# A PEER expert stage with V sums over four blocks of experts and 160 instead of 144 tokens by gathered rows

## The chip, the cores and the metric

The kernel runs on one core of a Trainium2 chip, as one launch. The metric is the time on the device in microseconds (us), lower is better; the median of three runs is given. A profile of one more execution stands beside them. The engines are called PE (TensorE), with PEld for its weight loads, DVE (VectorE), ACT (ScalarE), POOL (GpSimd) and SP (SyncE, which issues transfers here).

## The reference, cut to what matters

One layer of a hybrid decoder for 520 tokens (512 of a prompt with 16 learned ones ahead, whose rows are handled earlier, and 8 sampled ones). The change lies in its last part, a mixture of 128 x 128 = 16384 single-neuron experts. Each token has 8 heads; each head picks its best 16 experts by two sets of 128 keys:

```python
q = (x @ lp['peer_wq']).reshape(N, PEER_HEADS, 2, PEER_DHALF)
s = jnp.einsum('nhcd,ckd->nhck', q, lp['peer_subkeys']).astype(F32)
v1, i1 = lax.top_k(s[:, :, 0], PEER_TOPK)
v2, i2 = lax.top_k(s[:, :, 1], PEER_TOPK)
...
idx = e1 * N_KEYS + e2
gate = jax.nn.softmax(sc, axis=-1)
...
hid = jnp.einsum('td,thkd->thk', xb, u_tab[ib]).astype(F32)
hid = jax.nn.gelu(hid, approximate=False) * gb
return jnp.einsum('thk,thkd->td', hid.astype(xb.dtype), v_tab[ib])
```

`peer_u` and `peer_v` are tables of 16384 rows of 1024 floats (4 KB a row, 64 MB a table).

## The kernel before

Everything up to the expert mixer (projections, RWKV, attention, merge) is not touched. Four stages follow, each a block in which every engine runs its own list of instructions, tied together by semaphores.

**pick** (`peer_choose`, from L2073) computes queries and scores and finds the 16 best of each head (`top16`, DVE). It also computes hidden values (U·x) of some blocks of experts ahead of time, as fp32r matmuls in three terms (L2181). **spread** (`peer_spread`, from L2454) turns the picks into a dense gate matrix M of 128 x 128 experts by DT tokens: per iteration of four tokens DVE writes one-hot tiles A (L2596) and B (L2599), PE multiplies them (L2540), ACT and DMAs store the result to the DRAM tensors scratch_gates and scratch_last. Beside that PE computes hidden values of 12 more blocks in fp32 (L2528); SP and POOL issue the DMAs.

**experts** (`peer_experts`, from L2604) has two paths.

The *dense path* takes DT = 376 tokens. All 128 blocks of 128 experts are gone through in 64 pairs (class `Pair`). For a pair, U (1 MB) is loaded by SP, turned by PE (`turn`, L2741, through PSUM tile pU), split into a high part UH (ACT, `cut_u`, L2809) and a rest UL (DVE, `rest_u`, L2922). `product_u` (L2753) makes 48 matmuls: UH·xh, UH·xl, UL·xh for 8 slices of D and two blocks. ACT applies gelu (L2825), DVE multiplies with M (`gate`, L2930), ACT and POOL split G into GH and GL (`cut_g`, L2831; `rest_g`, L2885). V (1 MB) is split by ACT (`cut_v`, L2815) and POOL (`rest_v`, L2889) into VH and VL. `product_v` (L2766) makes, for each of the 8 slices of D, a group of 6 matmuls into one of three PSUM banks pV: VH·GH, VH·GL and VL·GH of two blocks. DVE adds each group to acc (`add`, L2934). 20 of the 64 pairs are "early" (off >= 4 and off % 3 == 1): their hidden values were computed in the two stages before and stored in scratch_hidden, so only 376 KB are loaded for them, and they are neither turned nor multiplied by U.

The *row path* takes the other 144 tokens. For 128 tokens with 128 picks each, POOL gathers 128 rows of U per pick (`gather`, L2895, an indirect DMA of 512 KB, 128 rows of 4 KB), and DVE (`use_row`) multiplies the tile with x, held in the PSUM tile pX, and sums along the row (L2942). A "wide" unit packs 16 tokens with 8 heads each into 128 partitions and takes 16 picks; its x and its sums are SBUF tiles (xw, yw) and not PSUM. In the second half of the stage (from body TURN on) the same picks are gathered from V, multiplied by gelu(hidden) times gate and added up (L2953). The rows land in SLOTS = 10 buffers; a gather waits until the row ten before has been used (semaphore `spent`).

The order is written out by hand. Body m of 62 has product_v and adds of pair p = m, product_u, gelu and gate of pair q = m + 1 and turns of pair r = m + 2. `schedule` runs two bodies straight and then two loops of five passes over PERIOD = 6 bodies, on PE, ACT and SP alike; POOL and DVE have all bodies written out. `share` gives how many rows a body uses: 6, 8 or none when the next pair is early, before scaling to K = 144 per half. Up to three rows stand before each gate, the rest after the adds, and in a body whose q is early none stands before a gate. POOL's body is rest_v, two rest_g, then the gathers for the rows that the next body uses ten later. SP's `load` issues U, M (two DMAs) and V in this order, each behind its wait for the buffer; V's is for VL of the pair before (L2727).

**store** (`store_rows`, from L2992) turns acc into rows and stores them, 112, 112, 112 and 40 tokens of the dense path, then the 128 and the 16.

Of the kernel before, what the change touches and what calls it, by code (L numbers as in the profile page):

```python
# [30 lines left out]
WIDE = 16  # L31
DT = TQ - SPARSE - WIDE
UNITS = [(0, 125), (125, 125), (250, 126), (DT, SPARSE)]
SLOTS = 10
# [2009 lines left out]
SPREAD = [(0, 120), (120, 120), (240, 104), (344, 32)]  # L2044
# [34 lines left out]
def peer_choose(nc, c, xn, eT, rows_of, gate_of, hscr, ahead):  # L2079
# [9 lines left out]
    units = lambda h: UN if h < PH else 1  # L2089
    with Stage(nc, "pick") as s:  # L2090
# [20 lines left out]
        Sw = s.sb("Sw", [P, 2, KEYS])  # L2111
        q16 = s.sb("q16", [P, 2, PH, WIDE])
        bestw = s.sb("bestw", [P, 1, TOPK])
        exw = s.sb("exw", [P, 1, 3, TOPK])
        zw = s.sb("zw", [P, 1])
# [48 lines left out]
        def _(pe):  # L2164
# [42 lines left out]
            def score_wide():  # L2207
                for e in range(2):
                    last = nc.tensor.matmul(pS[0:w, 2 * UN + e, :], q16[:, e, :, :].rearrange("p h t -> p (h t)"), kT[:, e, :],
                                            start=True, stop=True)  # L2210
                last.then_inc(scored, 1)
# [28 lines left out]
        def _(act):  # L2240
# [20 lines left out]
            def query(h, e):  # L2261
                q = 2 * h + e
                for a in range(2):
                    act.wait_ge(done, 2 * q + a + 1)
                    if h:
                        act.wait_ge(scored, h)
                    if a:
                        sc(nc)(q16[:, e, h, :], acc[:, 1, h2 - WIDE:h2], ACT.Copy)
                    sc(nc)(qT[:, e, a * h2:a * h2 + h2], acc[:, a, 0:h2], ACT.Copy).then_inc(queried, 1)
# [3 lines left out]
            def score(h):  # L2273
# [3 lines left out]
                if h == PH - 1:  # L2277
                    act.wait_ge(scored, PH + 1)
                    sc(nc)(Sw[:, :, :], pS[0:w, 2 * UN:2 * UN + 2, :], ACT.Copy).then_inc(copied, 1)
# [85 lines left out]
        def _(dve):  # L2365
# [40 lines left out]
            for h in range(PH + 1):  # L2406
# [8 lines left out]
                for js in ((0, 1), (2, 3)) if h < PH else ((0,),):  # L2415
# [7 lines left out]
                for e in range(2):  # L2423
# [6 lines left out]
            nc.vector.tensor_tensor(exw[:, :, 2, :], bestw[:, :, :], bestw[:, :, 0:1].to_broadcast([w, 1, TOPK]),  # L2430
# [14 lines left out]
            wide = slice(PH * TOPK, PH * TOPK + TOPK)  # L2445
            chain(nc.vector.tensor_reduce(zw[:, :], exw[:, :, 2, :], AX.X, ALU.add))
            chain(nc.vector.reciprocal(zw[:, :], zw[:, :]))
            nc.vector.tensor_scalar(gate_of[:, wide], exw[:, 0, 2, :], zw[:, 0:1], None, ALU.mult)
            chain(nc.vector.scalar_tensor_tensor(out=idf[:, 0:TOPK], in0=exw[:, 0, 0, :], scalar=float(KEYS), in1=exw[:, 0, 1, :],
                                                 op0=ALU.mult, op1=ALU.add))  # L2450
            nc.vector.tensor_copy(rows_of[:, wide], idf[:, 0:TOPK])


def peer_spread(nc, ins, c, xn, eT, mscr, mlast, hscr):  # L2454
# [8 lines left out]
    with Stage(nc, "spread") as s:  # L2463
# [11 lines left out]
        first, second, done, out = (s.sem(n) for n in ("first", "second", "done", "out"))  # L2475
# [15 lines left out]
        def _(pool):  # L2491
# [10 lines left out]
            table(1)  # L2502
            for n in range(NB):
# [3 lines left out]
            for b in range(2):  # L2507
                pool.wait_ge(kept[b], 16 * (NB // 2))

# [94 lines left out]
def peer_experts(nc, ins, c, xn, xh, xl, mscr, mlast, acc, ys, xw, yw, rows_of, gate_of, spare, hid, hscr):  # L2604
# [4 lines left out]
    ND = KD  # L2609
    PERIOD = 6  # L2610
    TURN = 2 + 5 * PERIOD
    KS = PH * TOPK
    K = KS + TOPK
    assert NB == 2 + 10 * PERIOD and EARLY == 2 * 20
    uv = ins["peer_u"][0].rearrange("(a b) d -> a b d", b=KEYS)
    vv = ins["peer_v"][0].rearrange("(a b) d -> a b d", b=KEYS)
    with Stage(nc, "experts") as s:
        U = [s.sb(f"U{b}", [P, 2, D]) for b in range(2)]
        V = [s.sb(f"V{b}", [P, 2, D]) for b in range(2)]
# [3 lines left out]
        VH = [s.sb(f"VH{b}", [P, 2, D], F32R) for b in range(2)]  # L2623
        VL = [s.sb(f"VL{b}", [P, 2, D], F32R) for b in range(2)]
        G = [s.sb(f"G{e}", [P, DT]) for e in range(2)]
        GH = [s.sb(f"GH{b}", [P, 2, DT], F32R) for b in range(2)]
        GL = [s.sb(f"GL{b}", [P, 2, DT], F32R) for b in range(2)]
# [5 lines left out]
        bank = lambda q, n: pV[(ND * q.off + n) % 3]  # L2633
        u_in, v_in, m_in = ([s.sem(f"{n}{b}") for b in range(2)] for n in ("u_in", "v_in", "m_in"))
# [11 lines left out]
        class Pair:  # L2646


            def __init__(self, off, i=None):
                self.off, self.i, self.b = off, i, off % 2  # L2650
# [11 lines left out]
            def ucount(self, per, n):  # L2662

                assert not self.early
                return self.at(per * self.nth + n, per * (PERIOD - 2))
# [5 lines left out]
            def blocks(self):  # L2671

                if self.early:
                    return bass.ds(self.at(2 * self.nth, 2 * 2), 2)
                return bass.ds(self.at(EARLY + 2 * self.nth, 2 * (PERIOD - 2)), 2)

# [9 lines left out]
        def schedule(eng, first, body, tail, between=None):  # L2686

            first()
            for m in range(2):
                body(Pair(m), Pair(m + 1), Pair(m + 2))  # L2690
            for lo, hi in ((0, 5), (5, 10)):
                with eng.Fori(lo, hi) as i:
                    for off in range(2, 2 + PERIOD):
                        body(Pair(off, i), Pair(off + 1, i), Pair(off + 2, i))
                if lo == 0 and between:
                    between()
            tail()

        def share(n):

            return 0 if n == TURN or Pair(n + 1).early else 8 if Pair(n + 2).early else 6

# [5 lines left out]
        def load(sp, q):  # L2708
# [10 lines left out]
            else:  # L2719
# [437 lines left out]
```

## Time and profile before

| what | before |
|---|---|
| median of three runs | 2377.03 us (2370.88 to 2378.16) |
| profiled execution, its own time | 2376.16 us |
| its span, first to last instruction | 2375.1 us |
| mean granted clock of TensorE | 0.944 |
| PE busy | 2175.3 us (92%) |
| PEld busy | 2020.8 us (85%) |
| DVE busy | 1664.8 us (70%) |
| POOL busy | 933.6 us (39%) |
| ACT busy | 835.2 us (35%) |
| moved by DMA | 447.91 MB, mean 189 GB/s |

Busy time is an average over all stages, so it tells little about one of them; the windows of single stages tell which engine sets the pace there. Matmuls are pipelined: a row's duration is longer than the distance to the next one. "PEclk" is the clock that TensorE was granted, 1.00 being full speed. The expert stage runs from about 1333 to 2358 us, spread from 1132, pick from about 890.

### The profile page before, as it was taken

To read this page: it belongs to the slowest core of one execution; us is meant where nothing else is said; L and a number is where in the kernel's file an instruction comes from. 1 tells how busy PE (TensorE), PEld (TensorE's weight loads), DVE (VectorE), ACT (ScalarE), POOL (GpSimd) and SP (SyncE) were. 2 spreads that over 40 slices of the span, in tenths; PEclk is the share of its full clock that TensorE was granted. 3 is DMA by queue.
4 is the path that set the end of the run, shared out by engine and by line. 5 is a ranking of instruction groups with operands and counts; after the bars stand their busy time and mean duration, and the time that the engine had idled before them with its cause. 6 is when DMAs were issued, how large, how long until landed. Compare 5 with 4: busy or idle time off the path is not lost. (4 is left out here: it accounts for less than half of the span.)

```text
span 2375.1 us, 45072 instructions
## 1 busy us (share of the span) xinstructions
PE 2175.3 (92%) x17132; PEld 2020.8 (85%) x17132; DVE 1664.8 (70%) x3402; ACT 835.2 (35%) x1500; POOL 933.6 (39%) x726
## 2 busy tenths in 40 slices
PE   8998988988788969998899699999999999999998
PEld 8897977756657969997787499999999999999997
DVE  6554745467745446997898177787787688888885
ACT  4223322144223233433677233333333333333321
POOL 3000000001220024665000367677777477777762
PEclk9999999979677989999899899999999999999999
DMA  4230012242855313222179978888887588888871
GB/s 145 76 95 16 5 40 77 64 121 84 306 174 176 103 37 109 91 80 95 64 199 232 325 259 309 301 307 317 293 306 296 198 306 323 342 303 323 338 271 37
DMA packets 257243, 447.91 MB, mean 189 GB/s; under 512 B 81632, under 2 KB 182427, under 8 KB 242108
## 3 DMA queue, kind: packets, MB, share of 16 engines
q1 hardware_dynamic: 206494, 265.81, 34.6%
q0 software_dynamic: 50176, 179.28, 20.0%
q8 instruction: 102, 1.67, 0.3%
q10 hardware_dynamic: 414, 0.69, 0.1%
q14 instruction: 57, 0.47, 0.1%
HBM read 401.22 MB, written 44.50 MB: 188 GB/s over the span
## 5 line engine op out<-in xcount | busy, mean ns | idle before, releaser
L2889 POOL TENSOR_TENSOR experts_VL<-experts_V,experts_VH 128x2048 fp32r<-128x2048 f32 x64 | 297.4, 4647 | 224.8 <-ACT experts_VH L2815 224.5
L2766 PE MATMUL experts_pV<-experts_GH,experts_VH 128*128 128x376 f32 x1024 | 360.3, 352 | 9.7 <-DVE keep_xT L2934 8.7
L2766 PE MATMUL experts_pV<-experts_GH,experts_VL 128*128 128x376 f32 x1024 | 344.0, 336 | 0.0
L2766 PE MATMUL experts_pV<-experts_GL,experts_VH 128*128 128x376 f32 x1024 | 342.9, 335 | 0.0
L2934 DVE TENSOR_TENSOR keep_xT<-experts_pV,keep_xT 128x376 f32<-128x376 f32 x512 | 273.3, 544 | 70.9 <-PE experts_pV L2766 70.7
L2753 PE MATMUL experts_pH<-keep_xl,experts_UH 128*128 128x376 f32 x704 | 236.6, 336 | 0.0
L2753 PE MATMUL experts_pH<-keep_xh,experts_UL 128*128 128x376 f32 x704 | 236.5, 336 | 0.0
L2753 PE MATMUL experts_pH<-keep_xh,experts_UH 128*128 128x376 f32 x704 | 236.2, 335 | 0.0
L2809 ACT ACTIVATE experts_UH<-experts_pU 128x512 fp32r<-128x512 f32 x176 | 105.1, 597 | 322.5 <-PE experts_pU L2741 322.5
L2766 PEld LDWEIGHTS experts_pV<-experts_GH,experts_VH 128*128 128x128 f32 x1024 | 195.1, 191 | 15.5 <-DVE keep_xT L2934 15.3
L2766 PEld LDWEIGHTS experts_pV<-experts_GL,experts_VH 128*128 128x128 f32 x1024 | 195.2, 191 | 0.0
L2766 PEld LDWEIGHTS experts_pV<-experts_GH,experts_VL 128*128 128x128 f32 x1024 | 194.3, 190 | 0.0
L2922 DVE TENSOR_TENSOR experts_UL<-experts_pU,experts_UH 128x512 fp32r<-128x512 f32 x176 | 121.3, 689 | 88.5 <-ACT experts_UH L2809 88.5
L2825 ACT ACTIVATE experts_pH<-experts_pH 128x376 f32<-128x376 f32 x88 | 41.2, 468 | 306.1 <-PE experts_pH L2753 306.1
L2885 POOL TENSOR_TENSOR experts_GL<-experts_G,experts_GH 128x376 fp32r<-128x376 f32 x128 | 130.9, 1044 | 6.8 <-ACT experts_GH L2831 6.8
L2753 PEld LDWEIGHTS experts_pH<-keep_xh,experts_UH 128*128 128x128 f32 x704 | 133.4, 189 | 0.0
L2753 PEld LDWEIGHTS experts_pH<-keep_xl,experts_UH 128*128 128x128 f32 x704 | 133.3, 189 | 0.0
L2753 PEld LDWEIGHTS experts_pH<-keep_xh,experts_UL 128*128 128x128 f32 x704 | 133.1, 189 | 0.0
L2741 PE MATMUL experts_pU<-keep_ident,experts_U 128*128 128x128 f32 x704 | 110.9, 281 | 21.6 <-DVE experts_UL L2922 19.5
L2311 POOL TENSOR_TENSOR pick_wl<-ahead_w,pick_wh 128x1024 fp32r<-128x1024 f32 x16 | 38.7, 2417 | 227.4 <-ACT pick_wh L2259 227.4
L1015 POOL IOTA later_dist<- 128x528 f32 x1 | 0.6, 571 | 319.2 <-POOLq L73 319.2
L2815 ACT ACTIVATE experts_VH<-experts_V 128x2048 fp32r<-128x2048 f32 x64 | 122.1, 1908 | 0.0
(520 smaller groups left out, 5695.0 us busy)
## 6 DMA issues: line engine op xcount, KB each, us to landing
experts_V<-in_peer_v SPq DMA_DIRECT2D x64, 1024.0 KB, 6.3
experts_U<-in_peer_u SPq DMA_DIRECT2D x44, 1024.0 KB, 8.7
experts_M<-scratch_gates SPq DMA_DIRECT2D x64, 344.0 KB, 3.1
keep_K<-in_cache_k SPq DMA_DIRECT2D x64, 256.0 KB, 4.6
keep_V<-in_cache_v POOLq DMA_DIRECT2D x64, 256.0 KB, 4.2
scratch_gates<-spread_M SPq DMA_DIRECT2D x2, 7680.0 KB, 36.7
ahead_U<-in_peer_u SPq DMA_DIRECT2D x24, 512.0 KB, 4.0
front_w<-in_w_in SPq DMA_DIRECT2D x22, 512.0 KB, 3.9
```

The lines of the kernel that those rows point to most:

```text
L1015: nc.gpsimd.iota(dist[:, :], pattern=[[-1, NP_]], base=META + 3 * P, channel_multiplier=1, allow_small_or_imprecise_dtypes=True).then_inc( ...
L2311: nc.gpsimd.tensor_tensor(wl[q % 2][:, :, :], wt[q % 2][:, :, :], wh[q % 2][:, :, :].bitcast(F32), ALU.subtract).then_inc(wlow, 1)
L2741: last = nc.tensor.transpose(pU[:, k, :], U[q.b][:, e, (4 * a + k) * P:(4 * a + k + 1) * P], c["ident"][:, :])
L2753: last = nc.tensor.matmul(pH[e][:, 0:DT], u[e][:, k, :], x[:, k, :], start=(k == 0 and n == 0), stop=(k == KD - 1 and n == 2))
L2766: last = nc.tensor.matmul(bank(q, n)[:, 0:DT], l, r, start=(t == 0), stop=(t == 5))
L2809: sc(nc)(UH[e][:, 4 * a:4 * a + 4, :], pU[:, :, :], ACT.Copy).then_inc(u_hi, 1)
L2815: sc(nc)(VH[q.b][:, :, :], V[q.b][:, :, :], ACT.Copy).then_inc(v_hi, 1)
L2825: sc(nc)(pH[e][:, 0:DT], pH[e][:, 0:DT], ACT.Gelu).then_inc(gelued, 1)
L2885: nc.gpsimd.tensor_tensor(GL[q.b][:, e, :], G[e][:, :], GH[q.b][:, e, :].bitcast(F32), ALU.subtract).then_inc(g_lo, 1)
L2889: nc.gpsimd.tensor_tensor(VL[q.b][:, :, :], V[q.b][:, :, :], VH[q.b][:, :, :].bitcast(F32), ALU.subtract).then_inc(v_lo, 1)
L2922: nc.vector.tensor_tensor(UL[e][:, 4 * a:4 * a + 4, :], pU[:, :, :], UH[e][:, 4 * a:4 * a + 4, :].bitcast(F32), ALU.subtract).then_inc(u_l ...
L2934: nc.vector.tensor_tensor(acc[:, n, 0:DT], bank(q, n)[:, 0:DT], acc[:, n, 0:DT], ALU.add).then_inc(added, 1)
```

## The change

- DT is 360 instead of 376; a second wide unit of 16 tokens goes by rows (WIDES = 2), so K = 160 rows a half, 320 gathers in all. SLOTS is 8. pick chooses for two wide units, spread has 90 iterations instead of 94, store has three tiles of 120, the 128 and two of 16.
- V sums go over four blocks: a `Step` takes half of D (4 slices) for two pairs, 12 matmuls a group, 4 groups a body, on two PSUM banks, so 256 adds instead of 512. V is loaded in half rows of 2 KB (two DMAs of 512 KB a body), three buffers, by ACT behind gelu(q, 0); VL overwrites V. GH and GL have four buffers. Body m has product_u, gelu and gate of pair m + 2 and turns of pair m + 3.
- pU has two banks, so a turn waits for the UL of two turns before.
- PE and SP loop five times over 12 bodies; ACT is written out in full.
- Rows: 5, 6 or 3 a body before scaling; up to two before each gate and one after each add.
- U of the first pair is loaded in the spread stage, by POOL's queue, into a tile u_first.

```diff
-WIDE = 16
-DT = TQ - SPARSE - WIDE
-UNITS = [(0, 125), (125, 125), (250, 126), (DT, SPARSE)]
-SLOTS = 10
+WIDE, WIDES = 16, 2
+DT = TQ - SPARSE - WIDES * WIDE
+UNITS = [(0, 120), (120, 120), (240, 120), (DT, SPARSE)]
+SLOTS = 8
...
-SPREAD = [(0, 120), (120, 120), (240, 104), (344, 32)]
+SPREAD = [(0, 120), (120, 120), (240, 88), (328, 32)]
...
-                for js in ((0, 1), (2, 3)) if h < PH else ((0,),):
+                for js in ((0, 1), (2, 3)) if h < PH else ((0, 1),):
...
             table(0)
             table(1)
+            pool.dma_start(u_first[:, :, :], uv[:, EARLY:EARLY + 2, :]).then_inc(ahead, 16)
...
-    PERIOD = 6
-    TURN = 2 + 5 * PERIOD
+    PERIOD = 12
+    EACH = PERIOD * 2 // 3
+    HALF = KD // 2
+    TURN = 31
     KS = PH * TOPK
-    K = KS + TOPK
+    K = KS + WIDES * TOPK
...
-        U = [s.sb(f"U{b}", [P, 2, D]) for b in range(2)]
-        V = [s.sb(f"V{b}", [P, 2, D]) for b in range(2)]
+        U = [u_first, s.sb("U1", [P, 2, D])]
+        V = [s.sb(f"V{b}", [P, 4, D // 2]) for b in range(3)]
...
+        VH = [s.sb(f"VH{b}", [P, 4, D // 2], F32R) for b in range(3)]
+        VL = [s.over(f"VL{b}", [P, 4, D // 2], F32R, f"V{b}", s) for b in range(3)]
...
-        pU = s.ps("pU", [P, 4, P])
+        pU = s.ps("pU", [P, 2, 4, P])
...
-        pV = [s.ps(f"pV{a}", [P, 512]) for a in range(3)]
+        pV = [s.ps(f"pV{a}", [P, 512]) for a in range(2)]
...
-            return 0 if n == TURN or Pair(n + 1).early else 8 if Pair(n + 2).early else 6
+        def steps(eng, body):
+            body(Step(0), Pair(2), Pair(3))
+            with eng.Fori(0, 5) as i:
+                for off in range(1, 1 + PERIOD):
+                    body(Step(off, i), Pair(off + 2, i), Pair(off + 3, i))
+            body(Step(NB - 1), Pair(NB + 1), None)
...
+            return 0 if n == TURN else 3 if Pair(n + 2).early else 6 if n + 3 < NQ and Pair(n + 3).early else 5
...
-            if q.after(2):
-                sp.wait_ge(v_lo, q.count(1, -1))
-            sp.dma_start(V[k][:, :, :], vv[:, at, :]).then_inc(v_in[k], 16)
+
+        def load_v(act, u):
+            k, half = u.b, slice(u.half * (D // 2), (u.half + 1) * (D // 2))
+            if u.off >= 3:
+                act.wait_ge(summed, u.count(4, -8))
+            for n, q in enumerate(u.pairs):
+                act.dma_start(V[k][:, 2 * n:2 * n + 2, :], vv[:, q.blocks(), half]).then_inc(v_in[k], 16)
...
-            if q.uafter(1) or st >= 1:
-                pe.wait_ge(u_lo, q.ucount(4, st))
+            if q.uafter(1) or st >= 2:
+                pe.wait_ge(u_lo, q.ucount(4, st - 1))
...
+        def product_v(pe, m, i):
+            if i == 0:
+                pe.wait_ge(v_lo, m.count(1, 1))
+                if m.half == 0:
+                    pe.wait_ge(g_lo, m.count(2, 4))
...
+            pe.wait_ge(added, m.count(4, i + 1))
+            terms = [(v[m.b][:, 2 * n + e, i * P:(i + 1) * P], g[q.g][:, e, :]) for n, q in enumerate(m.pairs)
+                     for e in range(2) for v, g in ((VH, GH), (VH, GL), (VL, GH))]
             for t, (l, r) in enumerate(terms):
-                last = nc.tensor.matmul(bank(q, n)[:, 0:DT], l, r, start=(t == 0), stop=(t == 5))
+                last = nc.tensor.matmul(pV[i % 2][:, 0:DT], l, r, start=(t == 0), stop=(t + 1 == len(terms)))
...
+            def body(m, q, r):
+                gelu(act, q, 0)
+                load_v(act, Step(m + 2))
                 if q.early:
-                    gelu(act, q, 0)
                     gelu(act, q, 1)
                     cut_u(act, r, 0)
-                    cut_v(act, q)
+                    cut_v(act, m + 1)
                     cut_g(act, q, 0)
...
             for m in range(NB):
-                all_of(Pair(m + 1))
+                rest_v(pool, m + 1)
+                for e in range(2):
+                    rest_g(pool, Pair(m + 2), e)
                 for n in range(until(m) + SLOTS, min(2 * K, until(m + 1) + SLOTS)):
                     gather(pool, n)
...
-            x, y = (pX, pX) if n % K < KS else (xw, yw)
+            x = y = pX if n % K < KS else wide[(n % K - KS) // TOPK]
...
                 for e in range(2):
-                    for one in range(0 if q.early else 3):
+                    for one in range(0 if q.early else 2):
                         if mine:
                             use_row(dve, mine.pop(0))
                     gate(dve, q, e)
-                for n in range(ND):
-                    if n % 2 == 0 and not r.early:
-                        rest_u(dve, r, n // 2)
-                    add(dve, p, n)
-                    if mine and n < ND - 2:
+                for i in range(HALF):
+                    if r and not r.early:
+                        rest_u(dve, r, i)
+                    add(dve, m, i)
+                    if mine:
                         use_row(dve, mine.pop(0))
...
-STORED = [(0, 112), (112, 112), (224, 112), (336, DT - 336)] + [(DT, SPARSE), (DT + SPARSE, WIDE)]
+STORED = [(0, 120), (120, 120), (240, 120)] + [(DT, SPARSE)] + [(DT + SPARSE + n * WIDE, WIDE) for n in range(WIDES)]
```

## Rows read from the trace of the kernel before

**Rows 1.** Windows of experts: us, busy PE, PEld, DVE, ACT, POOL, PEclk, DMA share, GB/s.
```profile
1400.00:1800.00 400.00, 400.00 (x2428) 395.40 (x2426) 317.30 (x577) 137.35 (x205) 285.85 (x198) 1.00 0.83 308
1800.00:1870.00 70.00, 62.70 (x352) 60.86 (x351) 53.06 (x77) 18.93 (x29) 45.57 (x31) 0.93 0.73 273
1870.00:2280.00 410.00, 406.01 (x2439) 396.56 (x2439) 342.85 (x474) 137.16 (x206) 296.95 (x209) 1.00 0.82 308
2280.00:2331.00 51.00, 42.70 (x236) 41.63 (x235) 44.97 (x48) 14.80 (x22) 29.27 (x15) 0.90 0.47 177
```

**Rows 2.** Waits of PE in the expert stage: us in total, times, longest.
```profile
PE experts_pU L2741 <- DVE experts_UL L2922: 19.5, 9, 4.5
...
PE experts_pX L2773 <- PEq L73: 7.2, 1, 7.2
```

**Rows 3.** Costliest groups of the page: busy us, mean ns | idle before, releaser.
```profile
L2889 POOL TENSOR_TENSOR experts_VL<-experts_V,experts_VH 128x2048 fp32r<-128x2048 f32 x64 | 297.4, 4647 | 224.8 <-ACT experts_VH L2815 224.5
L2766 PE MATMUL experts_pV<-experts_GH,experts_VH 128*128 128x376 f32 x1024 | 360.3, 352 | 9.7 <-DVE keep_xT L2934 8.7
...
L2934 DVE TENSOR_TENSOR keep_xT<-experts_pV,keep_xT 128x376 f32<-128x376 f32 x512 | 273.3, 544 | 70.9 <-PE experts_pV L2766 70.7
L2753 PE MATMUL experts_pH<-keep_xl,experts_UH 128*128 128x376 f32 x704 | 236.6, 336 | 0.0
...
L2922 DVE TENSOR_TENSOR experts_UL<-experts_pU,experts_UH 128x512 fp32r<-128x512 f32 x176 | 121.3, 689 | 88.5 <-ACT experts_UH L2809 88.5
```

**Rows 4.** Windows of matmuls alone: L2753 (376 columns), then L2195 (260).
```profile
1430.10:1438.20 8.10, 8.10 (x48) 8.01 (x47) 1.00 0.67 264
...
919.20:930.60 11.40, 11.35 (x96) 11.40 (x96) 1.00 0.55 155
```

**Rows 5.** Timeline of POOL and DVE at wide rows: start, duration in us.
```profile
1813.79 5.46 POOL L2889 TENSOR_TENSOR experts_VL<-experts_V,experts_VH 128x2048 fp32r<-128x2048 f32 x1 [4.01 <-ACT experts_VH L2815]
...
1813.58 1.22 DVE L2942 SCALAR_TENSOR_TENSOR experts_row<-experts_row,keep_xw 128x1024 f32<-128x1024 f32 x1
...
1814.73 5.61 DVE L2942 SCALAR_TENSOR_TENSOR experts_row<-experts_row,keep_xw 128x1024 f32<-128x1024 f32 x1
```

**Rows 6.** Groups of DVE by form, 1800 to 1870, then 2276 to 2331.
```profile
L2942 DVE SCALAR_TENSOR_TENSOR experts_row<-experts_row,keep_xw 128x1024 f32<-128x1024 f32 x10 | 21.3, 2174 | 0.0
...
L2953 DVE SCALAR_TENSOR_TENSOR keep_yw<-keep_xn,keep_yw 128x1024 f32<-128x1024 f32 x6 | 13.8, 2306 | 0.3
```

**Rows 7.** Timeline of ACT's queue at the start of the span.
```profile
2.37 0.37 ACTq L482 DMA_DIRECT2D front_rows<-in_rw_mu  x1
```

**Rows 8.** Timeline of PE at the start of the expert stage.
```profile
1339.17 0.66 PE L2741 MATMUL experts_pU<-keep_ident,experts_U 128*128 128x128 f32 x4 [2.08 <-DMA experts_U<-in_peer_u]
1341.24 1.11 PE L2741 MATMUL experts_pU<-keep_ident,experts_U 128*128 128x128 f32 x4 [1.41 <-DVE experts_UL L2922]
```

**Rows 9.** Timeline of DVE: a search of the wide unit; an iteration of spread.
```profile
1120.42 0.42 DVE L2376 FIND_INDEX8 pick_ci<-pick_bestw,pick_cand 128x8 uint32<-128x256 f32 x1
...
1296.32 0.69 DVE L2596 TENSOR_TENSOR spread_A<-keep_eT,keep_iota 128x512 f32<-128x512 f32 x1
...
1297.95 0.69 DVE L2596 TENSOR_TENSOR spread_A<-keep_eT,keep_iota 128x512 f32<-128x512 f32 x1
```

**Rows 10.** Groups of PE, 890 to 1132 (pick), then 1140 to 1300 (spread).
```profile
L2181 PE MATMUL pick_pH<-pick_xh,pick_UH 128*128 128x376 f32 x191 | 67.9, 355 | 8.3 <-POOL pick_UL L2316 8.3
...
L2528 PE MATMUL spread_pH<-keep_xn,spread_UT 128*128 128x376 f32 x192 | 75.2, 484 | 0.0
```

**Rows 11.** Timeline of PE where its loop jumps back.
```profile
1490.95 0.41 PE L2766 MATMUL experts_pV<-experts_GH,experts_VH 128*128 128x376 f32 x1
1491.21 0.33 PE L2766 MATMUL experts_pV<-experts_GL,experts_VH 128*128 128x376 f32 x1
```

**Rows 12.** DMA view of 1400 to 1800: a queue's packets; an issue's us to landing.
```profile
q8 instruction: 5, 0.08, 0.1%
...
experts_row<-in_peer_u,keep_rows_of POOLq DMA_INDIRECT x71, 8.8
```

More of the change, by code:

```diff
@@ L2474, in peer_spread @@
         pH = [s.ps(f"pH{b}", [P, 512]) for b in range(2)]
-        first, second, done, out = (s.sem(n) for n in ("first", "second", "done", "out"))
+        first, second, done, out, ahead = (s.sem(n) for n in ("first", "second", "done", "out", "ahead"))
         u_turned, cut, hidden, cleared = (s.sem(n) for n in ("u_turned", "cut", "hidden", "cleared"))
@@ L2684, in before, with __init__, count @@
                 return Pair(self.off - n, self.i)
[L2686 to L2697, printed above, removed]
+        class Step:
+            def __init__(self, off, i=None):
+                self.off, self.i, self.b, self.half = off, i, off % 3, off % 2
+                self.pairs = [Pair(off - self.half + n, i) for n in range(2)]
+            def count(self, per, n):
+                m = per * self.off + n
+                return m if self.i is None else self.i * (per * PERIOD) + m
+        def steps(eng, body):
[4 more added lines that the diff above has]
+            body(Step(NB - 1), Pair(NB + 1), None)
         def share(n):
-            return 0 if n == TURN or Pair(n + 1).early else 8 if Pair(n + 2).early else 6
+            return 0 if n == TURN else 3 if Pair(n + 2).early else 6 if n + 3 < NQ and Pair(n + 3).early else 5
         def until(n):
@@ L2718, in load @@
                 sp.dma_start(U[k][:, :, 0:DT], hscr[:, at, :]).then_inc(u_in[k], 16)
-            else:
+            elif q.i is not None or q.off:
                 sp.dma_start(U[k][:, :, :], uv[:, at, :]).then_inc(u_in[k], 16)
@@ L2748, in product_u @@
                     pe.wait_ge(x_lo, KD)
+                if not q.after(1):
+                    pe.wait_ge(x_rows, 3 + e)
                 if q.after(1):
@@ L2850, in first @@
-                cut_g(act, Pair(0), 1)
-                for st in range(4):
-                    cut_u(act, Pair(1), st)
-            def body(p, q, r):
+                for n in range(WIDES):
+                    for b in range(2):
+                        act.wait_ge(x_turned, 2 * n + b + 2)
+                        sc(nc)(wide[n][:, b * 512:(b + 1) * 512], turn_bank[n][b][:, :], ACT.Copy).then_inc(x_rows, 1)
+                for n in range(3):
+                    q = Pair(n)
+                    for st in range(4):
+                        cut_u(act, q, st)
+                    if n < 2:
+                        gelu(act, q, 0)
+                        if n == 0:
+                            cut_v(act, 0)
+                        cut_g(act, q, 0)
+                        gelu(act, q, 1)
+                        cut_g(act, q, 1)
@@ L2855, in body @@
+            def body(m, q, r):
+                gelu(act, q, 0)
+                load_v(act, Step(m + 2))
                 if q.early:
-                    gelu(act, q, 0)
                     gelu(act, q, 1)
                     cut_u(act, r, 0)
-                    cut_v(act, q)
+                    cut_v(act, m + 1)
                     cut_g(act, q, 0)
                 else:
-                    hidden_values(q)
-                    if not r.early:
+                    cut_v(act, m + 1)
+                    cut_g(act, q, 0)
+                    gelu(act, q, 1)
+                    if r and not r.early:
@@ L2864, in body @@
                         cut_u(act, r, 0)
                 cut_g(act, q, 1)
-                if not r.early:
+                if r and not r.early:
                     for st in range(1, 4):
```

257 lines of the change are left out of this document (128 added, 129 removed).

## The prediction, made before the change was run

> **What bounds the kernel now.** I read the windows of the stages first, then the waits of TensorE, then the costliest groups, then single timelines. The profiled execution took 2376.16 us (span 2375.1), 0.9 us under the median of 2377.03; the sums are made against 2376.16. In the windows [rows 1] the expert stage is the last 1000 us. From 1400 to 1800 PE is busy all 400 us at clock 1.00 while DVE has 317 and POOL 286: TensorE alone sets the pace, at 2428 records in 400 us, 6.07 per us. From 1870 to 2280 it does 2439 records in 410 us: at 6.07 that would be 401.8, so 8.2 us go to something else, DVE being at 343 of 410 there. Two stretches are slow: 1800:1870 (352 records, 58.0 us of work in 70) and 2280:2331 (236 records, 38.9 in 51), together 24.1 us lost. In the first, PE stands still for 7.3 us, and its clock of 0.93 costs 4.9 more: a microsecond of idling loses 1.67. The waits of PE over the stage [rows 2] are small, so what shortens PE's stream shortens the span; what relieves DVE, ACT or POOL does so only in the 8 and 24 us.
>
> **Columns (16 tokens leave the dense path).** U·x and V·G take 704 x 3 + 1024 x 3 = 5184 matmuls of 376 columns [rows 3]. Their price is not the "mean ns" there (pipelined) but the pitch: 48 in 8.10 us, 169 ns; the same kind of matmul at 260 columns, in the pick stage, runs 96 in 11.40 us, 119 ns [rows 4]. That is 50 ns over 116 columns, 0.43 ns each; a pitch in proportion to the columns would be 169/376 = 0.45. I take 0.45: 16 columns are 7.2 ns, and 5184 x 7.2 = **-37.3 us**, all on PE's path (0.43 would make it -35.7).
>
> **V sums over four blocks.** 12 matmuls a group instead of 6, so the same matmuls, and 256 adds instead of 512: 256 x 544 ns [rows 3] = 139 us less DVE work. The 32 more gathered rows put back 32 x 1.2 us = 39. In the first half this is off the path; in the second I let the 8.2 us go, since DVE was what was late: **-8** (0 to -10). Two PSUM banks for four groups a body: an add must end within one group (12 x 0.165 = 2.0 us) of its sum. Between two adds DVE has one UL (689 ns) and one row (1.2 us) and the add, 2.4, against the group plus four transposes, 2.3 or so: tight in the one body in three that has all of these, with 9.6 us of PE against 9.3 of DVE, and loose in the others. Cost 0.
>
> **Wide rows.** A wide row's instruction reads two SBUF operands; when it meets POOL's VL, both last some 5.5 us [rows 5], where a VL lasts 4.65 in the mean [rows 3] and a row's own instruction here 1.22 at best [rows 5], and the gate stands behind it on DVE; ten in this stretch mean 2.17 us, and at the end of the second half six mean 2.31 [rows 6]. This is what made the two slow stretches. There are now 64 such instructions instead of 32, 32 in each half. I set up DVE's sum for a period of three bodies (272 records before, 44.8 us at 6.07 per us; 240 of them are 7.2 ns shorter after: 43.1), with each of the three VL standing in DVE's way for its 4.65 us at the worst. Before: 14 wide rows x 1.22, 24 adds and 6 gates x 0.54, 8 UL x 0.69, 3 x 4.65 = 52.8, 8.0 us late; 16 rows are 1.14 periods, 9.1 late, x 1.67 = 15, where the rows lost 12. After: 15.5 rows, 12 adds, the rest the same = 48.1, 5.0 late; 32 rows are 2.06 periods, 10.3 late, x 1.67 = 17, scaled by 12/15 some 14. The 2 us more a half are inside the error: **0**, from -24 (both stretches heal) to +24 (they double).
>
> **V loads by ACT.** Two issues a body; the nearest rows are ACT's own issues at the start of the span, 0.37 us each [rows 7], so 0.75 us a body on ACT, which is busy 137 of 400 us [rows 1]. The wait in front of them is for sums of the body before, already done when gelu(q,0) has run; behind it stand cut_v, cut_g and the second gelu, for which DVE's gate waits. SP's queue loses 64 waits on VL that held the next U loads. Cost 0; if ACT were late by the issues, +0.75 x 62 = 46 at the very most; against that, what PE waits for most is DVE and the start of the stage, not ACT [rows 2].
>
> **Start of the stage.** PE waited 2.08 us for U, and 1.41 before each of the next turns [rows 8]. U of the first pair is fetched a stage earlier, and two banks of pU let a turn go while the one before is cut: 2.08 + 3 x 1.41 = 6.3 off the first pair, and, I assume, as much off the second; the second wide tile adds 8 transposes (2 x 1.11 us by the turns' rows) and two copies, three pairs are turned instead of two, ACT starts with four issues (1.5 us). **-4** (0 to -8).
>
> **Spread.** DVE's iteration for four tokens takes 1.63 us [rows 9]; four fewer are -6.5. The 256 hidden matmuls (192 of them in the row, of 484 ns [rows 10]) are 4% shorter, 256 x 20 = 5.2 us of busy PE, of which I take 3, as the two engines alternate. The stage's tail, its stores, stays; the new 1 MB load of U lies beside the work. **-9.5** (-2 to -12). **Pick:** a second wide unit adds five searches of 0.42 us [rows 9] and about as much in small DVE work, 2 to 4; narrower matmuls (three groups like the row's 191 [rows 10]) give back 574 x 7.2 ns = 4.1 if they are on the path: **0** (-4 to +4). **Store:** six row tiles before and after, 0.
>
> **Loop.** The loop of 12 bodies runs five times: four jumps back instead of eight of a loop half as long. At one jump the first product came 0.1 us late, 0.26 to the next matmul [rows 11] instead of 0.17 [rows 4]; the only PEq wait in the stage is 7.2 us [rows 2]. Four at 1 us, by the nearer row and some margin: **+4** (0 to 29). The trace of before shows a PE that hardly fetched: in 400 us, some 2400 matmuls with their weight loads, the instruction queue q8 moved 5 packets [rows 12]. The Trainium skill, "Runtime: NRT & Kernel Launch", section "Instruction fetch mechanics", speaks against the change here: PE's memory holds 2048 instructions, and a taken branch to a page not in it must wait for a fetch. By the trace's 272 records in three bodies, six bodies are 544 matmuls with as many weight loads, 1088, and twelve are 2176: by that page the old loop fits and the new one just doesn't, and each of its four jumps would wait.
>
> **Sum:** -37.3 - 8 + 0 - 4 + 4 - 9.5 + 0 = -54.8, so 2376.16 - 54.8 = **2321**.
>
> **Rivals.**
> 1. *Gathers land late (slower).* 320 gathers of 512 KB instead of 288, 8 buffers instead of 10, and V's load runs beside U's. DMA share is 0.83 at 308 GB/s [rows 1]; that window's 400 us x 308 = 123 MB become about 130 in 384 us, 338 GB/s, share 0.91. A gather lands in 8.8 us now [rows 12]. By the order of the code and these durations, in the body whose hidden values come from the early blocks no row is used before the gates; the gathers for the next rows go out about 14 us into the period and are wanted 8.5 later, with 2.2 of slack in DVE: 10.7 us. Above that DVE is late and PE stops. At 14 us of landing it is 3.3 x 1.67 = 5.5 us in each of 20 periods, +110: **2431**. It decides from 10.7, and eats the whole gain from 12.4 (1.65 x 1.67 x 20 = 55). Against it: PE waits for no gather by any row now, and the landing would have to grow by a fifth before anything is late. Chance 0.22, of which 0.16 slower, 0.06 near no change.
> 2. *Wide rows cost double:* two periods a half lose what one lost: +24, **2345**. 0.15.
> 3. *PE's loop doesn't stay in its memory:* four jumps of up to 7.2 us: +25, **2346**. 0.11.
> 4. *Columns don't pay,* as weight loads give the pitch: PEld is busy 395 of 400 us [rows 1]. Then the 37.3 are not won: **2358**. Against it: at 260 columns 96 weight loads went by in 11.40 us, one each 119 ns [rows 4]. 0.08.
>
> **How the numbers follow.** My forecast has 0.44; rivals 2, 3 and 4 all remain faster, 0.34. A measurement tells 0.3%, about 7 us, from no change. Faster by over that: 0.78; within: 0.06; slower: 0.16. The low end is 2321 less half of the wide rows' 24 and the lower ends of start and spread, 2300; the high end takes in 2345, 2346 and 2358 with the +4 of pick and some of rival 1: 2368.
>
> **What would show it.** Right: a pitch of 162 ns over 48 matmuls; from 1400 to 1800 PE still busy throughout at 1.00, near 2520 records; 256 adds; no wait of PE for DVE's adds; two stretches of 12 us at the wide rows; a spread stage some 10 us shorter. Wrong: gathers landing over 11 us with DVE waiting for row buffers (rival 1); waits on ACT's V issues; PE idle by PEq every 172 us (rival 3); the old pitch of 169 (rival 4); DMA share at 0.99, when transfers would be the bound.

## The result and the profile after

| | before | after |
|---|---|---|
| median | 2377.6 us (2370.9 to 2379.7, 4 runs) | 2351.3 us (2342.4 to 2356.4, 4 runs) |
| ratio | | 0.9892 (0.9870 to 0.9914) |
| profiled execution | 2376.16 us | 2342.38 us (span 2341.3), clock 0.942 |

The change makes the kernel 1.1% faster, some 26 us. The forecast was 55. The measured time lies inside the range and in the direction forecast, at less than half of the size. The profiled execution is the fastest of its four, 9 us under the median; a second one (run e1 below) took 2348.18.

The windows of the expert stage, after. Columns: us, busy PE, PEld, DVE, ACT, POOL with their numbers of instructions, PEclk, DMA share, GB/s.

```profile
1320.60:1400.00 79.40, 71.50 (x413) 70.24 (x414) 40.87 (x73) 32.76 (x55) 39.80 (x30) 0.88 0.68 245
1570.00:1720.00 150.00, 150.00 (x951) 149.27 (x950) 113.37 (x203) 56.49 (x84) 119.13 (x85) 1.00 0.94 347
1720.00:1745.00 25.00, 21.83 (x127) 21.48 (x126) 15.56 (x25) 5.29 (x8) 16.43 (x12) 0.93 0.80 288
1745.00:1875.00 130.00, 118.69 (x723) 117.20 (x722) 102.87 (x138) 42.68 (x64) 102.32 (x62) 0.95 0.77 276
1940.00:2090.00 150.00, 150.00 (x951) 149.27 (x950) 117.11 (x148) 55.06 (x83) 121.66 (x88) 1.00 0.95 354
2210.00:2290.00 80.00, 67.81 (x400) 65.48 (x399) 71.89 (x62) 22.13 (x33) 68.35 (x37) 0.94 0.74 272
```

Where nothing disturbs it, PE does 951 records (matmuls in the trace) in 150 us, 6.34 per us against 6.07 before [rows 1], and it does so in both halves: the gain of the shorter matmuls is all there, and the second half is no longer late. But three kinds of stretches fall behind 6.34. The start of the stage, 1320:1400, holds 413 records, 65.1 us of work in 79.4. The window 1720:1745, one of four like it, holds 127 records, 20.0 us of work in 25. The two windows with the wide rows hold 723 and 400: 114.0 us of work in 130 and 63.1 in 80, together 32.9 us lost, where before it was 24.1.

The waits of PE in the stage, after (total us, times, longest), to be read beside [rows 2] ("issue" means that nothing in the profile is seen to end the wait, PEq is PE's sequencer):

```profile
PE experts_pH L2777 <- DVE experts_UL L2953: 19.1, 4, 7.2
PE experts_pU L2763 <- DVE experts_UL L2953: 12.1, 6, 3.7
PE experts_pH L2777 <- issue: 10.9, 4, 3.2
```

The third line is new: four stops. The first is new in its place too: product_u stands and waits for a UL of DVE.

**The four stops.** Timeline of PE at one of them (start, duration, [idle before, what ended it]):

```profile
1725.27 0.33 PE L2792 MATMUL experts_pV<-experts_GH,experts_VL 128*128 128x360 f32 x1
1728.77 0.66 PE L2777 MATMUL experts_pH<-keep_xh,experts_UH 128*128 128x360 f32 x1 [3.17 <-issue]
1729.23 0.50 PE L2777 MATMUL experts_pH<-keep_xl,experts_UH 128*128 128x360 f32 x1
1729.53 0.50 PE L2777 MATMUL experts_pH<-keep_xh,experts_UL 128*128 128x360 f32 x1
```

The four begin at 1551, 1725, 1919 and 2096, where PE's loop of 12 bodies begins again, and last 1.7, 3.2, 2.9 and 3.2 us (2.0 to 3.5 from the start of one matmul to that of the next). After this one the matmuls come 0.30 us apart for a while, where they came 0.16 and 0.17 before: the granted clock is 0.93 over the 25 us of the window, so part of it ran at the lower level of 1.2 GHz. It is 0.93 at the two later stops too, and 1.00 in the window of the first and shortest, 1545:1570. The queue of instructions in 300 us of the regular stage, 1400 to 1700 (packets, MB, share of the DMA engines), after:

```profile
q8 instruction: 17, 0.28, 0.4%
```

In the same 300 us before, q8 moved 5 packets, as in [rows 12] for 400. In the 5 us around the stop above, 1724 to 1729, it moved two of them:

```profile
q8 instruction: 2, 0.03, 4.9%
```

In the kernel before, the jump shows no stop. The lines of [rows 11] are not at one: they are the first products behind a turn, and look alike behind other turns. Its loop begins with the product_u of a body without turns, at every second place like this one:

```profile
1492.91 0.33 PE L2766 MATMUL experts_pV<-experts_GH,experts_VL 128*128 128x376 f32 x1
1493.09 0.33 PE L2753 MATMUL experts_pH<-keep_xh,experts_UH 128*128 128x376 f32 x1
```

From 1380 us to the end of the stage, all 42 first matmuls of a product_u that follow a product_v come 0.17 or 0.18 us after it.

**The wide rows.** Timelines of DVE, POOL and PE around 1804, after:

```profile
1803.67 7.99 DVE L2974 SCALAR_TENSOR_TENSOR experts_row<-experts_row,keep_wide 128x1024 f32<-128x1024 f32 x1 [3.43 <-DMA experts_row<-in_peer_u,keep_rows_of]
...
1811.60 0.68 DVE L2953 TENSOR_TENSOR experts_UL<-experts_pU,experts_UH 128x512 fp32r<-128x512 f32 x1
...
1804.20 4.59 POOL L2920 TENSOR_TENSOR experts_VL<-experts_V,experts_VH 128x2048 fp32r<-128x2048 f32 x1
1808.73 1.84 POOL L2916 TENSOR_TENSOR experts_GL<-experts_G,experts_GH 128x360 fp32r<-128x360 f32 x2
...
1814.59 0.66 PE L2777 MATMUL experts_pH<-keep_xh,experts_UH 128*128 128x360 f32 x1 [6.98 <-DVE experts_UL L2953]
```

One wide row, 1.22 us by itself [rows 5], takes 7.99: its record begins half a microsecond before that of POOL's VL and ends 1.09 us after POOL's second GL (1810.57). It stands through all three of POOL's operations, which follow each other without a gap. Behind it on DVE stands the UL that product_u needs, and PE stops for 6.98 us. The Trainium skill, "SBUF — State Buffer", section "SBUF: two separate sides", calls the ports that DVE and POOL share an exclusive lock: the instruction that starts first has it for its whole length, and the other blocks. The trace agrees that one blocks. It does not show that order: this row's record begins 0.53 us before VL's, and then POOL's next operation went ahead of the waiting row, twice in a row.

Not every meeting ends like this. Four wide rows of this execution stood through VL and both GL, and right behind each lies one of the four stops of product_u (2.82, 6.98, 2.11 and 7.18 us, the 19.1 of the list). Seven others were let in behind VL, like the row in [rows 5], and held up POOL's GL instead. Here the row ends 1.10 us after VL:

```profile
1768.91 4.77 POOL L2920 TENSOR_TENSOR experts_VL<-experts_V,experts_VH 128x2048 fp32r<-128x2048 f32 x1
...
1771.36 3.42 DVE L2974 SCALAR_TENSOR_TENSOR keep_xn<-keep_xn,keep_wide 128x1024 f32<-128x1024 f32 x1
```

What decides between the two is not shown. The rows in front of the two longest stops had also come late: DVE had waited 3.43 us for the gather of the one above, and 4.13 for the other's. POOL issues gathers behind VL and GL. By the order of the buffers the gather of the row at 1803.67 is the one that POOL issued at 1793.96, behind two GL that had taken 3.86 us beside other wide rows, where the two above took 1.84:

```profile
1789.95 3.86 POOL L2916 TENSOR_TENSOR experts_GL<-experts_G,experts_GH 128x360 fp32r<-128x360 f32 x2
1793.96 1.75 POOL L2926 DMA_INDIRECT experts_row<-in_peer_u,keep_rows_of  x1 [0.15 <-issue]
```

So a meeting can hold up both the row and the gathers behind it.

### The profile page after: what moved, and what is told of

It is laid out like the page before. It is cut to its first block and busy times, and to the rows that moved or that the text cites. A ratio compares the mean times of both kernels' runs of the same rounds, so it can differ in the third digit from the quotient of the medians.

```text
span 2341.3 us, 44080 instructions
## 1 busy us (share of the span) xinstructions
PE 2127.3 (91%) x17124; PEld 1988.5 (85%) x17124; DVE 1595.8 (68%) x3203; ACT 830.7 (35%) x1494; POOL 990.3 (42%) x759
## 5 line engine op out<-in xcount | busy, mean ns | idle before, releaser
L2792 PE MATMUL experts_pV<-experts_GH,experts_VH 128*128 128x360 f32 x1024 | 349.7, 342 | 0.2
L2792 PE MATMUL experts_pV<-experts_GH,experts_VL 128*128 128x360 f32 x1024 | 334.5, 327 | 0.0
L2792 PE MATMUL experts_pV<-experts_GL,experts_VH 128*128 128x360 f32 x1024 | 334.3, 326 | 0.0
L2777 PE MATMUL experts_pH<-keep_xh,experts_UH 128*128 128x360 f32 x704 | 238.3, 339 | 30.0 <-DVE experts_UL L2953 19.1
L2777 PE MATMUL experts_pH<-keep_xh,experts_UL 128*128 128x360 f32 x704 | 237.2, 337 | 0.0
L2777 PE MATMUL experts_pH<-keep_xl,experts_UH 128*128 128x360 f32 x704 | 236.7, 336 | 0.0
L2966 DVE TENSOR_TENSOR keep_xT<-experts_pV,keep_xT 128x360 f32<-128x360 f32 x256 | 135.1, 528 | 77.5 <-PE experts_pV L2792 75.5
L2916 POOL TENSOR_TENSOR experts_GL<-experts_G,experts_GH 128x360 fp32r<-128x360 f32 x128 | 132.6, 1056 | 16.0 <-ACT experts_GH L2856 16.0
L2961 DVE TENSOR_TENSOR experts_G<-experts_pH,experts_M 128x360 f32<-128x360 f32 x128 | 67.6, 529 | 103.2 <-issue 52.2
L2850 ACT ACTIVATE experts_pH<-experts_pH 128x360 f32<-128x360 f32 x88 | 40.0, 455 | 273.7 <-PE experts_pH L2777 273.3
```

Of the source, the lines that this page charges most:

```text
L2777: last = nc.tensor.matmul(pH[e][:, 0:DT], u[e][:, k, :], x[:, k, :], start=(k == 0 and n == 0), stop=(k == KD - 1 and n == 2))
L2792: last = nc.tensor.matmul(pV[i % 2][:, 0:DT], l, r, start=(t == 0), stop=(t + 1 == len(terms)))
L2850: sc(nc)(pH[e][:, 0:DT], pH[e][:, 0:DT], ACT.Gelu).then_inc(gelued, 1)
L2916: nc.gpsimd.tensor_tensor(GL[q.g][:, e, :], G[e][:, :], GH[q.g][:, e, :].bitcast(F32), ALU.subtract).then_inc(g_lo, 1)
L2961: nc.vector.tensor_tensor(G[e][:, :], pH[e][:, 0:DT], M[q.b][:, e, :], ALU.mult).then_inc(gated, 1)
L2966: nc.vector.tensor_tensor(acc[:, n, 0:DT], pV[i % 2][:, 0:DT], acc[:, n, 0:DT], ALU.add).then_inc(added, 1)
```

## The experiments

Two theories stood first. **Theory:** the missing gain went to the loop's jumps (some 17 us) and to the wide rows (some 32), at different places. **Rival:** gathered rows come too late, with 8 buffers and a DMA share of 0.94.

**e1, the changed kernel again.** No edit.

> The changed kernel once more, unchanged, as the base for the other runs and for a second look. Its four executions so far took 2342.4 to 2356.4 us, the profiled one being the fastest. Theory: the time again lies there, median near 2351; about 17 us are lost at the four jumps of PE's loop (stops of 2.0, 3.5, 3.3 and 3.5 us and the lower clock after them) and about 31 us at the wide rows, and an execution nearer 2351 loses more at one of these places. Rival (late gathers): the slower executions lose time at other places, where DVE waits for a gathered row.

Measured: 2347.2 us (2344.1 to 2349.2), ratio 0.9881 (0.9865 to 0.9898). The windows of its wide rows:

```profile
1747.00:1880.00 133.00, 118.27 (x713) 115.89 (x711) 106.73 (x135) 42.58 (x64) 97.27 (x61) 0.95 0.75 269
2214.00:2294.00 80.00, 68.13 (x401) 65.92 (x400) 72.38 (x62) 22.14 (x33) 68.34 (x37) 0.94 0.74 274
```

713 records are 112.5 us of work in 133, and 401 are 63.2 in 80: 37.3 us lost instead of 32.9. Of the 5.8 us between the two profiled executions 4.4 lie here, so how the wide rows meet POOL differs from one execution to the next. At the four jumps 15.3 us are lost, where it was 17. No wait of PE names a gather, and DVE's two longest waits for one among the wide rows, 2.8 and 3.7 us, lie in the same two windows as in the first profile; the rival's other places do not show.

**e2, PE's bodies written out.**

```diff
             first()
-            steps(pe, body)
+            for m in range(NB):
+                body(Step(m), Pair(m + 2), Pair(m + 3) if m + 3 < NQ else None)
```

> PE's 62 bodies written out instead of a loop of 12 bodies run five times; all else as in the changed kernel. Theory (the stop is the jump itself): the four stops go and with them some 17 us, 2351 to about 2334. Rival (the stop is a wait for UL or for a gate in that body, which happens to be the first of the loop): the four stops stay and the time stays near 2351. Second rival: straight code has to be fetched without end and PE starves; stops appear all over and the time is above 2351.

Measured: 2331.9 us (2329.8 to 2335.2), 15.4 under e1. PE's waits by issue are gone, and those for DVE's UL stay; q8 moves 15 packets in 300 us:

```profile
PE experts_pH L2777 <- DVE experts_UL L2954: 15.0, 4, 7.1
PE experts_pU L2763 <- DVE experts_UL L2954: 14.1, 6, 4.3
PE experts_pX L2799 <- PEq L73: 6.2, 1, 6.2
```

The first rival falls: the same waits in the same bodies, without the jump, cost nothing. So does the second: straight code is fetched in time. And the loop of 12 bodies moved 17 packets where straight code moved 15: it was fetched anew on every pass, and saved no fetching at all.

**e3, no wide row reads two SBUF operands.**

```diff
-            x = y = pX if n % K < KS else wide[(n % K - KS) // TOPK]
+            x = y = pX
```

> All row instructions take pX in PSUM, the wide ones too, so none reads two SBUF operands; the results of the two wide units of 16 tokens are left out by this. Gathers, counts and order are as before. Theory (the wide rows stand still while POOL runs VL and both GL): PE's stops at the end of each half go, 15.0 + 16.3 us of loss, 2351 to about 2320. Rival (those stretches are slow because gathers come late or because the half changes over): they stay, 2345 to 2351.

Measured: 2316.7 us (2313.8 to 2320.7), 30.5 under e1. PE's waits for UL fall to those at the stage's start and at the change of halves; the four stops of the loop stay:

```profile
PE experts_pH L2777 <- issue: 11.3, 4, 3.3
PE experts_pU L2763 <- DVE experts_UL L2953: 9.8, 4, 4.2
```

The gathers were the same in number and bytes, and they no longer came late: among these rows DVE's longest waits for one are 0.8 and 1.8 us, where they were 2.8 and 3.7 in e1. So the slow stretches come from the meeting with POOL, which holds up rows and gathers, and not from the gathers themselves or the change of halves.

**e4, the wide rows at other places.** In each half a list gives every place its row; the wide ones go to bodies without turns.

```diff
+            slots = [(m, j) for m in range(lo, hi) for j in range(until(m + 1) - until(m))]
+            a = [s for s in slots if s[0] + 3 < NQ and Pair(s[0] + 3).early and s[1] < 3]
+            c = [s for s in slots if s[0] % 3 == 0 and s[1] == 2]
+            mine = sorted((a + c)[0:K - KS])
...
-            x = y = pX if n % K < KS else wide[(n % K - KS) // TOPK]
+            col = columns[n]
+            x = y = pX if col < KS else wide[(col - KS) // TOPK]
```

> Same work, another order of the rows: in each half the 32 wide rows are not the last ones but are taken as the first three rows of the bodies without turns and the third row of a few others, where POOL issues gathers by the trace of the changed kernel. Theory: most meetings of a wide row with VL or GL go, and 20 to 28 of the 31 us come back: 2323 to 2331. Rival (wherever they stand, they meet POOL): the stops are spread over the stage and the time is 2345 or more.

Measured: 2312.0 us (2309.6 to 2314.3), ratio 0.9738 (0.9722 to 0.9755): 35.3 under e1, more than expected and nearly all that e1's profile showed as lost there (37.3). It is also 4.7 us under e3. Of the 4.8 us between the two profiled executions 1.3 lie ahead of the stage (it begins at 1325.26 in e3 and 1323.97 here) and some 3.5 in the four windows of 25 us at the jumps, with 523 records in e3 and 545 here; none is shown to come from the rows. The wide rows of the first half that land in one of the two groups of buffers (experts_row; the others lie in keep_xn), by form (busy us, mean ns), first after, then e4:

```profile
L2974 DVE SCALAR_TENSOR_TENSOR experts_row<-experts_row,keep_wide 128x1024 f32<-128x1024 f32 x16 | 32.7, 2067 | 3.4 <-DMA experts_row<-in_peer_u,keep_rows_of 3.4
```

```profile
L2993 DVE SCALAR_TENSOR_TENSOR experts_row<-experts_row,keep_wide 128x1024 f32<-128x1024 f32 x16 | 19.1, 1218 | 0.4 <-DMA experts_row<-in_peer_u,keep_rows_of 0.4
```

Those in keep_xn go from 1904 to 1222 ns. At a place in the period where POOL issues gathers, a wide row costs what any row does (1213 and 1216 ns).

**e5, e2 and e4 together.**

> PE's bodies written out and the wide rows placed in the bodies without turns, both together. Theory: the two losses lie at different places and add: straight code alone gave 2347.2 to 2331.9 (15.4), placing alone 2347.2 to 2312.0 (35.3), so 2347.2 - 50.7 = 2296.5, say 2293 to 2301, and no stop of PE over 1 us is left between the start and the end of the stage but one at the change of halves. Rival (they share a cause): less than their sum, 2305 or more.

Measured: 2296.8 us (2291.4 to 2300.0), ratio 0.9669 (0.9652 to 0.9686). The two parts add up within the spread of the runs (2347.2 - 15.4 - 35.3 = 2296.5), so they don't share a cause. It is the fastest version. Its second half, and all waits of PE that are left from the start of the stage to the end:

```profile
1850.00:2250.00 400.00, 400.00 (x2526) 398.19 (x2524) 310.33 (x389) 142.42 (x214) 322.27 (x230) 1.00 0.94 348
```

```profile
PE experts_pU L2781 <- DVE experts_UL L2972: 8.7, 4, 3.1
PE experts_pX L2817 <- PEq L73: 6.2, 1, 6.2
PE store_pt L3072 <- DVE store_rows L3093: 2.6, 1, 2.6
PE store_pt L3077 <- PEq L73: 0.9, 1, 0.9
```

2526 records in 400 us: what the prediction asked of a right step (2520). With the DMA share at 0.94 PE never waits for what a gather brings.

**e6, one wide unit.** 376 tokens on the dense path and 144 by rows, as before; V sums, ACT's loads, 8 buffers and the loop stay.

```diff
-WIDE, WIDES = 16, 2
+WIDE, WIDES = 16, 1
```

> The changed kernel with 376 tokens on the dense path and 144 by rows as before the change (one wide unit, the old pieces of the units, of spread and of the stores); V sums over four blocks, V loads by ACT, 8 buffers, the loop of 12 bodies and U fetched ahead stay. Theory: the matmuls go back to 169 ns (+38), spread and pick lose some 10, the jumps still cost 16, the wide rows some 15 less than 31, so 2347 + 38 + 10 - 15 = 2380, about the kernel before: the gain of the change is the 16 tokens and the new V sums alone give nothing or lose. Rival (the new V sums carry the gain, as half of the adds are gone): 2355 or less.

Measured: 2358.5 us (2356.0 to 2362.8), ratio to before 0.9921 (0.9903 to 0.9939). I expected 2380, and the rival 2355 or less; it is much nearer to the rival. The windows of its wide rows:

```profile
1815.00:1862.00 47.00, 41.43 (x243) 40.58 (x242) 34.79 (x40) 15.71 (x24) 32.99 (x21) 0.96 0.79 294
2280.00:2330.00 50.00, 46.27 (x267) 45.10 (x266) 42.31 (x38) 15.87 (x22) 38.38 (x19) 0.97 0.55 208
```

At this kernel's rate of 6.10 per us (884 records in the 145 us from 1400) that is 39.8 of 47 and 43.8 of 50: 13.4 us lost, where I had left 16, and e1 lost 37.3, where I had put 31. So the second wide unit doesn't double the loss, it nearly triples it: 23.9 us more, 9 of my error of 21.5. Another 5 lie in the start of the stage, with one wide tile less to turn (331 records in its first 63.5 us, 9.2 lost, where e1 has 411 in 79.0 and loses 14.2); the rest is in terms of 1 to 3 us. All of the change but the 16 tokens (V sums, V loads, U fetched ahead, two banks for pU, the loop) is worth 18 us net, and no run splits it further. The 16 tokens, from e6 to e1, bring only some 10.

**e7, half of the gathered bytes.** Gathers and row instructions take 64 partitions.

> Each gather fetches 64 instead of 128 rows, into half of the partitions, and the row instructions take those 64; the other half of the row path's sum is left out. The number of gathers and row instructions stays; the bytes of the row path halve. Theory (gathers are not late enough to stop PE): no change within 5 us, 2342 to 2352. Rival (the busy DMA makes rows late and this costs part of the gain): 2335 or less.

Measured: 2361.0 us (2359.1 to 2367.2), 14 slower than e1, which neither theory has. The DMA queues show why it tells nothing on late gathers: the DMA share from 1400 to 1700 stayed high, at 0.96, though the rate fell to 242 GB/s. The software queue with the gathers took 39.0% for 27.4 MB, where it had taken 49.4% for 56.1, and U landed later, in 12 us instead of 9. The load was not taken away. PE's waits for a UL in front of a turn rose to 24.4 us in 12, where the two profiles of the changed kernel have 12.1 in 6 and 16.2 in 8; what made the UL late is not shown.

**e8, the long loop alone, in the kernel before.** PE's two loops of six bodies become one of twelve; nothing else changes.

```diff
-            schedule(pe, first, body, tail)
+            period[0] = 2 * PERIOD
+            first()
+            for m in range(2):
+                body(Pair(m), Pair(m + 1), Pair(m + 2))
+            with pe.Fori(0, 5) as i:
+                for off in range(2, 2 + 2 * PERIOD):
+                    body(Pair(off, i), Pair(off + 1, i), Pair(off + 2, i))
+            tail()
```

> The kernel before, with PE's loop alone changed: one loop of 12 bodies run five times in place of two loops of six bodies run five times each; the same instructions in the same order. Theory (a loop of that length is fetched again and PE stops at each of four jumps): the same stops of 2 to 3.5 us as in the changed kernel, 12 to 17 us: 2376 to 2388 or 2393, and the instruction queue moves about 15 packets in 300 us instead of 5. Rival (the stops belong to the new order of waits in the changed kernel): 2376 within 4 us.

Measured: 2391.3 us (2390.1 to 2391.6), ratio 1.0070 (1.0053 to 1.0086): 17.7 us slower. Its waits of PE have the new line, and q8 moves 17 packets in 300 us instead of 5:

```profile
PE experts_pU L2742 <- DVE experts_UL L2931: 18.6, 9, 4.5
PE experts_pH L2754 <- issue: 12.8, 4, 3.4
PE experts_pV L2767 <- DVE keep_xT L2943: 9.1, 10, 3.8
```

With that the long loop's jump is shown from both sides: put into the old kernel it costs 17.7 us, taken out of the new one it gives back 15.4. PE's loop alone was changed here, so the 12 packets more are for its code.

**e9, six buffers.** e5 with SLOTS = 6.

> Straight PE code and placed wide rows (2296.8 us in the other run), with 6 buffers for gathered rows instead of 8. With 8, DVE waits for rows some 45 us in all, at most 2.1 us at a time, and PE never waits for it. Theory (the 8 buffers have a few us to spare, so the rival of late gathers was near but not met): with two fewer, gathers go out about two rows (5 us) later, DVE is late in every period and PE with it: 2330 or more. Rival (there is ample room): 2297 to 2305.

Measured: 2379.7 us (2371.3 to 2390.9), 83 over e5. PE now waits for DVE's adds, and DVE for rows:

```profile
PE experts_pV L2810 <- DVE keep_xT L2985: 45.3, 18, 4.5
```

```profile
DVE keep_xn L2994 <- DMA keep_xn<-in_peer_u,keep_rows_of: 58.8, 34, 4.8
```

The rival's mechanism is real and lies two buffers away; with 8 it costs nothing that these runs show.

## Why the prediction was wrong, point by point

Against the profiled execution of the changed kernel (2342.38, so -33.8), at 6.34 records per us, 5900 of them in the stage:

| term | predicted | measured |
|---|---|---|
| columns | -37.3 | 5900 / 6.07 - 5900 / 6.34: -41, of it -5 that e6 has too, with 376 columns (6.10) |
| second half | -8 | -8, the same 951 in 150 us in both halves |
| wide rows | 0 | 32.9 - 24.1: +9 (+13 in e1) |
| jumps | +4 | +17 (145 records in 25 us, then three windows like 1720:1745; +15 in e1) |
| start | -4 | 14.3 lost of 79.4 us; before 17.3 of 66.6 (299 records from 1333.4 to 1400): -3 |
| spread and pick | -9.5 | the stage begins at 1320.69 instead of 1333.45: -12.8 (1322.18 in e1: -11.3) |
| store | 0 | +1 |

These add up to some -38; 4 us are left that I can put down to no place.

- **Columns, second half, start, spread:** right, within 4 us each. The weight loads did not set the pitch; rival 4 falls. That PE's rate rises a little, 6.07 to 6.10, even with 376 columns (e6) was in no step.
- **The jumps are the first step that failed.** I priced a jump at 0.1 us "and some margin" by [rows 11], and misread those lines, which are not at a jump: the small loop's jump shows no stop at all. And any row of the small loop is one of the case that the change does away with. The words next to it were right: the small loop hardly fetches, and twelve bodies are 2176 matmuls and weight loads. The Trainium skill, "Runtime: NRT & Kernel Launch", section "Instruction fetch mechanics", spoke against the change at this point with 2048 instructions and a stall at a taken branch, and the traces agree: 17 packets instead of 5, and stops of 1.7 to 3.2 us. That page of the Trainium skill puts the stall at a target outside "the current 2-page window"; with its pages of 256 instructions that would stop the small loop of 1088 as well, which the traces do not show. Counted in lost records, with the lower clock behind three of the four stops, a jump costs 2 to 5 us. Rival 3 was right, at about half of its price: 11 to 13 more than the forecast, where it had 25.
- **The wide rows are the second.** My sum for a period let a row stand through one VL, 4.65 us, as the long row of [rows 5] does, which ends 1.09 us behind its VL. The trace after shows four rows that stand through VL and both GL, up to 7.99 us, and that the UL behind them, not the gate, is what PE waits for. I had put "the 2 us more a half" inside the error and the step at 0. Rival 2 was half right, +9 to +13 of its +24. And the 24 us of the lower end were there to be had: by e4, placing the rows gives 35.
- **Together** the two steps are short by 13 + 9 = 22 in the profiled execution and 11 + 13 = 24 in e1, most of the 28 by which the forecast missed the medians. I had kept rivals 2 and 3 apart, with a chance each. They stand on different engines and could come at once, and did: 2321 + 13 + 11 = 2345.
- **Late gathers (rival 1)** did not come as a cause of their own. From 1400 to 1700 a gather landed in 9.4 to 9.5 us (medians of the two groups of buffers), under the 10.7 that I had worked out. But in the second half, 1940 to 2090, one group's median is 12.2, and PE still does its 951 records in 150 us. First 1400 to 1700, then 1940 to 2090 (number, median us to landing):

```profile
experts_row<-in_peer_u,keep_rows_of POOLq DMA_INDIRECT x53, 9.4
keep_xn<-in_peer_u,keep_rows_of POOLq DMA_INDIRECT x53, 9.5
...
experts_row<-in_peer_v,keep_rows_of POOLq DMA_INDIRECT x29, 9.7
keep_xn<-in_peer_v,keep_rows_of POOLq DMA_INDIRECT x28, 12.2
```

So 10.7 was not the bound for every gather. e9 shows that the margin is less than two buffers.
- **V loads by ACT, two banks for pV:** no wait of PE names either.

## What to carry to other kernels

Price a loop's jump by whether its body is fetched again: count its instructions, and look whether the instruction queue is quiet while the present loop runs; and make sure that the lines which you price it by lie at the jump. Where DVE has instructions with two SBUF operands and POOL runs chains of its own, read from a period of the timeline where POOL does not compute, and put them there; by e4 that cost nothing and was worth more than the change itself. When two unlucky cases concern different resources, add them once before giving the range's middle.

## What the runs showed that was not expected

- A DVE instruction with two SBUF operands whose record begins before POOL's was not let in between POOL's operations: 7.99 us through one VL (4.59) and two GL (0.92 each). Others were let in behind VL (3.42 us at 1771.36).
- A loop of 12 bodies made as many instruction fetches (17 packets in 300 us) as the same code without a loop (15).
- Gathers of 64 rows instead of 128 moved half of the bytes in four fifths of the DMA time (39.0% against 49.4% of it). The other queues' time for their bytes rose as well (q1: 25.0 MB in 23.0%, then 24.6 MB in 31.0%), so this is no price of a gather alone.
- How rows meet POOL varies between executions of the same kernel: 32.9 us lost in one, 37.3 in the other.
